# Laying out the 32x32 blocks with their number outermost in the mixers of a hybrid attention layer, with new instruction orders

## The chip, the cores and the metric

The kernel runs on the 8 cores of one Trainium2 chip. The cores hold different blocks of 256 tokens and do not exchange data: each computes the projections of all blocks and the state that its own block needs. The metric is the time of one execution in device microseconds, that of the slowest core.

## The reference

One layer of a bidirectional linear-attention backbone in fp32: 2048 tokens and 256 context tokens, width 1024. After a norm and an input projection, two head groups run a scan in each direction; then come an output projection, a residual, and a SwiGLU. The change is in the first group, the gated delta rule with four heads of 128. Cut to what matters:

```python
lower  = where(strict, (k*beta) @ k.T * decay, 0)       # per chunk and head
system = lower + eye(c)
sol    = triangular_solve(system, [v*beta | k*beta*exp(gc)], lower=True)
u, w   = sol
qk     = (q @ k.T) * decay
def step(s, ...):                                       # chunk after chunk
    v_new = u - w @ s
    o     = q*exp(gc) @ s + qk @ v_new
    s     = s * exp(g_last) + (k*exp(g_last - gc)).T @ v_new
```

The second group, gated linear attention, has a state of its own, decayed for each key channel.

## The kernel before

Three stages follow one another, each a block in which the five engines run their own instruction lists and meet only at semaphores; a stage begins when all engines have ended the one before. `stage_project` makes the projections, `stage_mixers` the scans (550 to 870 us in the profile), `stage_ffn` the output projection and the SwiGLU. The change is in `stage_mixers` alone.

The mixers work in chunks of 128 tokens, eleven steps (0 and 1 the context, 2 to 8 the chain of other blocks, 9 and 10 the own block) in two lanes, d = 0 and d = 1, which hold the two directions, or in the chain the two halves of a block. A step has two parts.

The first does not depend on the state. `gates`, `gate_rows` and `key_products` are TensorE products; `exponentials` and `decays` are ScalarE's; `sums`, `decayed_k` and `system` (L2068) are VectorE's. `system` writes the 128x128 lower triangle of four heads. It is inverted by blocks: `pack` copies the four 32x32 blocks on its diagonal into `blocks_in`, for a group of up to three steps (`GROUPS`: steps 0 to 2, 3 to 5, 6 to 8, 9 and 10) and all heads, 32 blocks in all on 4 x 32 partitions. `turn_blocks` (L2120) turns each 32x32 square with the partitions, so that a partition holds one block, and `solve_steps` (L1177) inverts all blocks of the group at once, in 31 steps of a product and a sum. VectorE does this for the first group, in pieces (`few(k)`) between its other work, and GpSimd for the other three. `turn_solved` (L2127) turns the result back, once by rows and once by columns; `spread` (L1748) copies the blocks of one step and lane into its 128x128 inverse and two helpers. `level_t4`, `level_xy4`, `level_t5` and `level_y5` then fill the rest of the inverse by products on TensorE, with ScalarE's copies (`copy_t4` to `copy_y5`) between them.

The second part is the recurrence: `state_k` (TensorE), `residual` (VectorE), `solve` (TensorE: the inverse times the residual), `new_v` (VectorE), `update_a` (TensorE), `new_state_a` (VectorE). In the chain lane 1 starts from lane 0's new state, and `turn_a` ends the step. `states_b` and `update_b` are the state of the second group; `exponents`, `scores` and `out_b` its output in steps 9 and 10.

The order on every engine is written out by hand, call by call, at the end of its section, and an engine waits in that order. `copy` on ScalarE is an activation with Copy (L1716). Before, a block stands in `blocks_in` with its number innermost:

```python
ins = copy(blocks_in[r, :, u:u + HA], src[r, :, SUB * b:SUB * b + SUB].rearrange("p h c -> p c h"))   # pack_blocks
by_head = lambda x, b: x[blk32(b), :, u:u + HA].rearrange("p c h -> p h c")                           # spread
```

so a `pack` writes, and a `spread` reads, with a step of 32 numbers (128 bytes). Each `pack` is four such copies, each `spread` eight. GpSimd packs the groups 0 and 1, ScalarE the groups 2 and 3.

Of the kernel before, what the change touches and what calls it, by code (L numbers as in the profile page):

```python
# [15 lines left out]

# [20 lines left out]
HA = 4  # L37
# [945 lines left out]
SUB = 32  # L983
# [55 lines left out]
def stage_mixers(nc, t, rec, ext, mod_sums, sel, unit, early, keep, wout_in, sums_halves, sums_in, outb, ends, z, z_in):  # L1039
    dirs = (0, 1)  # L1040
    with ExitStack() as ctx:
# [57 lines left out]
        sysn_done, packed, inv_zero = sem("sysn_done"), sem("packed"), sem("inv_zero")  # L1099
# [153 lines left out]
        def _(pe):  # L1253
# [193 lines left out]
            gates(0, 0)  # L1447
            key_products(0, 0)
            gate_rows(0, 0)
            gates(1, 0)  # L1450
            update_b(0, 0)
            key_products(1, 0)
            gate_rows(1, 0)
            key_products(0, 1)
            gates(0, 1)
            update_b(1, 0)
            gates(1, 1)
            both(gate_rows, 1)
            key_products(1, 1)
            update_b(0, 1)  # L1460
            gates(0, 2)
            update_b(1, 1)
            gates(1, 2)
            gate_rows(0, 2)
            both(key_products, 2)
            gate_rows(1, 2)
# [3 lines left out]
            update_b(0, 2)  # L1470
            gates(1, 3)
            gate_rows(0, 3)
            key_products(1, 3)
            gate_rows(1, 3)
            gates(0, 4)
            update_b(0, 3)
            gates(1, 4)
            key_products(0, 4)
            gate_rows(0, 4)
            key_products(1, 4)  # L1480
            gates(0, 5)
            update_b(1, 3)
            gate_rows(1, 4)
            update_b(0, 4)
            gate_rows(0, 5)
            key_products(0, 5)
            update_b(1, 4)
            gates(1, 5)
            key_products(1, 5)
            gate_rows(1, 5)  # L1490
            both(gates, 6)
            key_products(1, 6)
            level_t4(1, 0)
            update_b(0, 5)
            level_t4(0, 0)
            level_xy4(1, 0)
            update_b(1, 5)
            level_t5(1, 0)
            state_k(0, 0)
            gate_rows(1, 6)  # L1500
            state_k(1, 0)
            level_xy4(0, 0)
            key_products(0, 6)
            level_t5(0, 0)
            gate_rows(0, 6)
            both(level_y5, 0)
            level_t4(1, 1)
            level_t4(0, 1)
            solve(0, 0)
            update_b(0, 6)  # L1510
            update_a(0, 0)
            level_xy4(0, 1)
            solve(1, 0)
            level_xy4(1, 1)
            update_b(1, 6)
            level_t5(0, 1)
            update_a(1, 0)
            level_y5(0, 1)
            state_k(0, 1)
            level_t5(1, 1)  # L1520
            both(gates, 7)
            level_t4(0, 2)
            level_y5(1, 1)
            gate_rows(1, 7)
            state_k(1, 1)
            level_xy4(0, 2)
            key_products(1, 7)
            key_products(0, 7)
            solve(1, 1)
            solve(0, 1)  # L1530
            update_a(1, 1)
            update_a(0, 1)
            level_t4(1, 2)
            gate_rows(0, 7)
            level_t5(0, 2)
            level_xy4(1, 2)
            state_k(0, 2)
            level_y5(0, 2)
            update_b(0, 7)
            level_t5(1, 2)  # L1540
            solve(0, 2)
            key_products(0, 8)
            update_a(0, 2)
            update_b(1, 7)
            key_products(1, 8)
            state_k(1, 2)
            level_y5(1, 2)
            both(gates, 8)
            level_t4(0, 3)
            gate_rows(0, 8)  # L1550
            solve(1, 2)
            gate_rows(1, 8)
            update_a(1, 2)
            level_xy4(0, 3)
            level_t4(1, 3)
            state_k(0, 3)
            key_products(1, 9)
            level_t5(0, 3)
            level_xy4(1, 3)
            level_y5(0, 3)  # L1560
            key_products(0, 9)
            both(update_b, 8)
            level_t4(0, 4)
            solve(0, 3)
            both(gates, 9)
            level_t5(1, 3)
            level_xy4(0, 4)
            update_a(0, 3)
            level_y5(1, 3)
            level_t5(0, 4)  # L1570
            state_k(1, 3)
            solve(1, 3)
            level_y5(0, 4)
            level_t4(1, 4)
            update_a(1, 3)
            level_xy4(1, 4)
            gate_rows(1, 9)
            gate_rows(0, 9)
            state_k(0, 4)
            level_t4(0, 5)  # L1580
            level_t5(1, 4)
            solve(0, 4)
            query_products(0, 9)
            update_a(0, 4)
            level_y5(1, 4)
            level_xy4(0, 5)
            key_products(0, 10)
            state_k(1, 4)
            level_t4(1, 5)
            level_t5(0, 5)  # L1590
            gates(0, 10)
            solve(1, 4)
            query_products(1, 9)
            gate_rows(0, 10)
            key_products(1, 10)
            level_y5(0, 5)
            gates(1, 10)
            update_a(1, 4)
            level_xy4(1, 5)
            gate_rows(1, 10)  # L1600
            state_k(0, 5)
            query_products(0, 10)
            solve(0, 5)
            query_products(1, 10)
            level_t5(1, 5)
            update_a(0, 5)
            level_y5(1, 5)
            state_k(1, 5)
# [1311 lines left out]
```

## Time and profile before

| | us |
|---|---|
| median of 3 runs | 1126.91 (1119.36 to 1132.71) |
| the profiled execution | 1124.5 |
| its span on the slowest core (core 5) | 1122.7 |
| spans of the 8 cores | 1109.5 to 1122.7 |
| ScalarE, VectorE and TensorE busy in the span | 527.1, 631.9, 1003.5 |

The profile is of one execution on its slowest core. A line names the engine, the line of the kernel, the operation, the tiles it writes and reads, how often it ran, and the time of one or of all; in square brackets stands how long the engine had stood still before it and what ended that. Busy shares over the whole span mix three stages with different limits, so the stage is read by stretches.

### The profile page before, as it was taken

Reading aid. Unit: us, or ns where it says so; the run is one execution under the profiler, and the core shown is the slowest. Engines: PE = TensorE matmul, PEld = TensorE weight load, DVE = VectorE, ACT = ScalarE, POOL = GpSimd, SP = SyncE. Lnnn points to the kernel's source line nnn. Section 1 sums busy time; section 2 is a strip of 40 time slices with the busy share of each in tenths; the row PEclk is TensorE's granted clock in tenths of the full one; section 3 lists DMA queues with packets and bytes.
Section 4 is the critical chain, followed back from the end, with each engine's and each line's share of the span. In section 5 each row is a group of like instructions: output and inputs, shape, how many; then the busy total and the mean of one; then the engine's idle time right before and its main releaser. Section 6 shows DMA issues by size and latency. Waiting matters only on the chain. (4 is left out here: it accounts for less than half of the span.)

```text
span 1122.7 us, 19048 instructions; the slowest of 8 cores (1109.5 to 1122.7 us)
## 1 busy us (share of the span) xinstructions
PE 1003.5 (89%) x7266; PEld 880.2 (78%) x7266; DVE 631.9 (56%) x1361; ACT 527.1 (47%) x1110; POOL 221.0 (20%) x344
## 2 busy tenths in 40 slices
PE   5799999999999999979886698978897979999996
PEld 1397989889898898969675587867687539999995
DVE  0385556565555655336187677674566464555554
ACT  0545344343444434164253689878741343444442
POOL 0020202102020120202231480778432000000000
PEclk9898999999999999999897699989899889999998
DMA  9844362525336142455386244211152904455430
GB/s 279 268 130 122 114 185 64 186 62 175 118 119 207 53 175 84 171 179 201 134 253 189 72 133 123 88 57 58 41 178 65 289 29 151 169 184 209 171 131 38
DMA packets 57963, 158.58 MB, mean 141 GB/s; under 512 B 6769, under 2 KB 34193, under 8 KB 51218
## 3 DMA queue, kind: packets, MB, share of 16 engines
q1 hardware_dynamic: 57874, 157.38, 43.1%
q8 instruction: 58, 0.95, 0.3%
q14 instruction: 31, 0.25, 0.1%
HBM read 126.01 MB, written 31.34 MB: 140 GB/s over the span
## 5 line engine op out<-in xcount | busy, mean ns | idle before, releaser
L471 PE MATMUL acc<-h_hi,first_r 128*128 128x256 f32 x640 | 120.9, 289 | 3.6 <-DVE h_lo_r L757 3.6
L478 PE MATMUL acc<-w_hi_r,h_hi 128*128 128x512 f32 (+1 forms) x320 | 115.6, 361 | 0.0
L478 PE MATMUL acc<-w_hi_r,h_lo_r 128*128 128x512 f32 (+1 forms) x320 | 113.7, 355 | 0.0
L478 PE MATMUL acc<-w_lo_r,h_hi 128*128 128x512 f32 (+1 forms) x320 | 113.3, 354 | 0.0
L969 POOL TENSOR_TENSOR sq<-ytmp 128x512 f32<-128x512 f32 x20 | 23.3, 1163 | 425.2 <-ACT ytmp L629 425.2
L471 PEld LDWEIGHTS acc<-h_hi,first_r 128*128 128x128 f32 x640 | 103.3, 197 | 4.0 <-DVE h_lo_r L757 4.0
L2617 PE MATMUL ga<-h_hi,gu_hi 128*128 128x256 f32 x352 | 100.2, 285 | 4.0 <-DVE h_lo_r L2759 4.0
L2617 PE MATMUL ga<-h_lo_r,gu_hi 128*128 128x256 f32 x352 | 100.2, 285 | 0.0
L2617 PE MATMUL ga<-h_hi,first_r 128*128 128x256 f32 x352 | 100.0, 284 | 0.0
L629 ACT ACTIVATE ytmp<-ytmp 128x512 f32<-128x512 f32 x38 | 24.0, 632 | 158.0 <-DVE ytmp L830 158.0
L471 PE MATMUL acc<-h_lo_r,first_r 128*128 128x256 f32 x320 | 92.1, 288 | 0.0
L471 PE MATMUL acc<-h_hi,w_hi_r 128*128 128x256 f32 x320 | 91.6, 286 | 0.0
L471 PE MATMUL acc<-h_hi,w_lo_r 128*128 128x256 f32 x320 | 90.4, 283 | 0.0
L471 PE MATMUL acc<-h_lo_r,w_hi_r 128*128 128x256 f32 x320 | 90.3, 282 | 0.0
L779 DVE SCALAR_TENSOR_TENSOR mod_acc<-mod_w,silu_c,mod_acc 128x256 f32<-128x256 f32 x112 | 54.0, 482 | 36.9 <-DMA mod_w<-w_mod_rest 32.6
L2617 PEld LDWEIGHTS ga<-h_hi,gu_hi 128*128 128x128 f32 x352 | 67.6, 192 | 5.2 <-DVE h_lo_r L2759 4.4
L478 PEld LDWEIGHTS acc<-w_hi_r,h_hi 128*128 128x128 f32 x320 | 61.1, 191 | 11.2 <-issue 4.6
L2617 PEld LDWEIGHTS ga<-h_lo_r,gu_hi 128*128 128x128 f32 x352 | 67.3, 191 | 0.8
L2617 PEld LDWEIGHTS ga<-h_hi,first_r 128*128 128x128 f32 x352 | 67.4, 191 | 0.0
L478 PEld LDWEIGHTS acc<-w_hi_r,h_lo_r 128*128 128x128 f32 x320 | 60.9, 190 | 7.5
L478 PEld LDWEIGHTS acc<-w_lo_r,h_hi 128*128 128x128 f32 x320 | 61.2, 191 | 6.7
L825 DVE TENSOR_SCALAR ytmp<-acc,convc 128x256 f32<-128x256 f32 x76 | 33.2, 478 | 57.5 <-PE acc L471 57.5
(334 smaller groups left out, 2475.3 us busy)
## 6 DMA issues: line engine op xcount, KB each, us to landing
records<-recb SPq DMA_DIRECT2D x9, 2832.0 KB, 11.2
first<-w_gate_up SPq DMA_DIRECT2D x22, 1024.0 KB, 6.1
mod_w<-w_mod_rest SPq DMA_DIRECT2D x128, 128.0 KB, 2.3
rin<-records SPq DMA_DIRECT2D x22, 512.0 KB, 4.0
wd<-w_down SPq DMA_DIRECT2D x22, 512.0 KB, 3.9
w_lo<-w_piece SPq DMA_DIRECT2D x4, 2048.0 KB, 15.2
xt<-x_chain SPq DMA_DIRECT2D x7, 1024.0 KB, 6.6
first<-records SPq DMA_DIRECT2D x22, 256.0 KB, 4.6
```

Of the source, the lines that this page charges most:

```text
L471: mm = pe.matmul(a[:, c * BT:(c + 1) * BT], w[:, k, at], h[:, k, :], start=k == 0 and n == 0, stop=k == KD - 1 and n == 2)
L478: mm = pe.matmul(a[:, 0:GROUP_COLS[g]], h[:, k, tok], w[:, k, :], start=k == 0 and n == 0, stop=k == KD - 1 and n == 2)
L629: act.activation(y, y, ACT.Silu).then_inc(silu_done, 1)
L779: ins = dve.scalar_tensor_tensor(out=acc_c, in0=w, scalar=silu_c[:, 0, k:k + 1], in1=acc_c, op0=ALU.mult, op1=ALU.add)
L825: ins = dve.tensor_scalar(y, u, w, None, ALU.mult)
L969: pool.tensor_tensor(sq[:, i % 2, :], y, y, ALU.mult).then_inc(sq_raw, 1)
L2617: mm = pe.matmul(GA[2 * (f % 2) + m][:, 0:BT], w[:, m, k, :], h[:, k, :], start=k == 0 and n == 0, stop=k == KD - 1 and n == 2)
```

## The change

1. The five 32x32 tiles keep their size, but `blocks_in`, `turned_rows` and `turned_cols` hold the blocks with their number outermost, so that a block's row of 32 numbers is contiguous. `pack` writes and `spread` reads in runs of 32. `blocks` and `solved`, on which the solve works, stay as they were.
2. The turnings on VectorE carry the step in their place: `turn_blocks` reads with it, `turn_solved` writes both of its results with it.
3. The first group's packs of lane 0 go from GpSimd to ScalarE; the semaphore `packed` becomes one for each lane.
4. The orders of TensorE, ScalarE and VectorE are written anew, and two waits of GpSimd follow the split semaphore.

The title that came with the change also says that all spreads are on ScalarE; they are there in both versions.

The diff, cut to the edits outside the orders and the parts of the orders that are spoken of below:

```diff
-        sysn_done, packed, inv_zero = sem("sysn_done"), sem("packed"), sem("inv_zero")
+        sysn_done, packed, inv_zero = sem("sysn_done"), pair("packed"), sem("inv_zero")
...
-                ins = copy(blocks_in[r, :, u:u + HA], src[r, :, SUB * b:SUB * b + SUB].rearrange("p h c -> p c h"))
-            ins.then_inc(packed, 1)
+                ins = copy(blocks_in[r, u:u + HA, :], src[r, :, SUB * b:SUB * b + SUB])
+            ins.then_inc(packed[d], 1)
...
             def pack(d, n):
+                if n == 0:
+                    act.wait_ge(zero_p, 1)
                 wait_to_pack(act, d, n)
...
-                by_head = lambda x, b: x[blk32(b), :, u:u + HA].rearrange("p c h -> p h c")
+                by_head = lambda x, b: x[blk32(b), u:u + HA, :]
...
+            both(exponentials, 0)
+            both(decays, 0)
+            exponentials(0, 1)
+            pack(0, 0)
+            exponentials(1, 1)
             both(decays, 1)
-            both(exponentials, 2)
+            exponentials(0, 2)
+            pack(0, 1)
+            exponentials(1, 2)
             both(decays, 2)
+            pack(0, 2)
...
-                    wait(dve, packed, 2 * q)
+                    wait(dve, packed[1], q)
...
-                dve.wait_ge(packed, 2 * (GROUPS[g][-1] + 1))
+                for d in dirs:
+                    dve.wait_ge(packed[d], GROUPS[g][-1] + 1)
...
-                dve.transpose(blocks[:, :, :].rearrange("p a b -> p (a b)"), blocks_in[:, :, :].rearrange("p a b -> p (a b)")).then_inc(blocks_done, 1)
+                dve.transpose(blocks[:, :, :], blocks_in[:, :, :].rearrange("p u c -> p c u")).then_inc(blocks_done, 1)
...
-                dve.transpose(turned_rows[:, :, :].rearrange("p a b -> p (a b)"), solved[:, :, :].rearrange("p a b -> p (a b)")).then_inc(turned_done, 1)
-                dve.transpose(turned_cols[:, :, :], solved[:, :, :].rearrange("p a b -> p b a")).then_inc(turned_done, 1)
+                dve.transpose(turned_rows[:, :, :].rearrange("p u a -> p a u"), solved[:, :, :]).then_inc(turned_done, 1)
+                dve.transpose(turned_cols[:, :, :].rearrange("p u b -> p b u"), solved[:, :, :].rearrange("p a b -> p b a")).then_inc(turned_done, 1)
...
             turn_blocks(0)
-            few(1)
...
-            few(4)
-            sums(1, 5)
-            few(16)
+            sums(1, 5)
+            few(7)
             sums(0, 5)
+            few(3)
             turn_solved(0)
+            system(0, 5)
+            decayed_k(0, 5)
             system(1, 5)
+            decayed_k(1, 5)
             states_b(4)
-            decayed_k(0, 5)
-            system(0, 5)
-            decayed_k(1, 5)
+            turn_blocks(1)
+            sums(0, 6)
+            load_stays()
             states_b(5)
-            turn_blocks(1)
...
             for n in GROUPS[0]:
-                both(pack, n)
+                pack(1, n)
             for n in GROUPS[1]:
                 both(pack, n)
-            pool.wait_ge(packed, 2 * GROUPS[2][0])
+            for d in dirs:
+                pool.wait_ge(packed[d], GROUPS[2][0])
```

In the new order of VectorE `turn_blocks(2)` also moves behind `new_state_a(0, 3)` (it stood ahead of it), and the 31 solve steps are called as `few` of 4, 2, 7, 4, 4, 7 and 3 (before: 1, 2, 2, 1, 4, 1, 4 and 16). On ScalarE `decays(0, 8)` moves behind `spread(0, 4)`, and `decays(1, 7)` ahead of the last copies of step 2. On TensorE only one of the two `exponents` of step 9 stays ahead of the copies of step 6.

## Rows read from the trace of the kernel before

**Rows 1.** Stretch: us, busy us of PE, PEld, DVE, ACT, POOL; clock, DMA, GB/s.
```profile
624.10:637.00 12.90, 9.87 (x101) 9.01 (x102) 8.27 (x25) 11.78 (x35) 4.40 (x10) 0.60 0.02 3
637.00:680.40 43.40, 40.41 (x457) 36.21 (x456) 30.22 (x91) 38.09 (x110) 33.45 (x62) 1.00 0.49 143
680.40:704.80 24.40, 20.60 (x232) 18.39 (x232) 14.61 (x45) 22.89 (x68) 1.11 (x2) 1.00 0.36 107
704.80:747.50 42.70, 35.39 (x365) 32.08 (x364) 30.15 (x82) 35.16 (x100) 34.77 (x62) 1.00 0.28 82
747.50:795.30 47.80, 40.91 (x427) 33.17 (x428) 28.40 (x65) 37.79 (x100) 37.40 (x65) 0.90 0.19 56
795.30:869.80 74.50, 62.61 (x534) 54.67 (x533) 46.22 (x94) 33.02 (x89) 24.04 (x20) 0.95 0.32 100
```

**Rows 2.** ScalarE's groups by shape, 545 to 875: busy us, mean ns | idle before.
```profile
L1716 ACT ACTIVATE low<-turned_cols 32x128 f32<-32x128 f32 x72 | 30.4, 422 | 0.8
...
L1742 ACT ACTIVATE decay<-decay 128x512 f32<-128x512 f32 x22 | 13.9, 630 | 0.0
...
L1716 ACT ACTIVATE corner<-bank_i 32x128 f32<-32x128 f32 x44 | 11.7, 267 | 5.0 <-PE bank_i L1317 4.3
L1716 ACT ACTIVATE blocks_in<-sring 32x128 f32<-32x128 f32 x24 | 10.2, 423 | 0.3
...
L1835 ACT ACTIVATE outb<-bank_c 128x512 f32<-128x512 f32 x2 | 1.2, 597 | 6.8 <-PE bank_c L1444 6.8
```

**Rows 3.** VectorE's groups by shape, 545 to 875: turnings and first solve step.
```profile
L2137 DVE STREAM_TRANSPOSE turned_cols<-solved 128x1024 f32<-128x1024 f32 x4 | 7.6, 1892 | 0.0
...
L2136 DVE STREAM_TRANSPOSE turned_rows<-solved 128x1024 f32<-128x1024 f32 x4 | 5.0, 1240 | 1.6 <-POOL solved L1190 1.6
L2125 DVE STREAM_TRANSPOSE blocks<-blocks_in 128x1024 f32<-128x1024 f32 x4 | 4.9, 1236 | 2.4 <-ACT blocks_in L1716 2.4
...
L1190 DVE TENSOR_TENSOR solved<-solved,first 128x31 f32<-128x31 f32 x2 | 0.4, 201 | 0.1
L1187 DVE TENSOR_TENSOR first<-blocks,solved 128x31 f32<-128x31 f32 x2 | 0.4, 200 | 0.1
```

**Rows 4.** VectorE's timeline: start us, us, what [idle before <- what ended it].
```profile
592.70 0.16 DVE L2056 COPY gsm<-bank_g 128x4 f32<-128x4 f32 x1 [3.45 <-PE bank_g L1258]
...
623.99 1.09 DVE L2074 SCALAR_TENSOR_TENSOR sring<-bank_k,first,decay 128x128 f32<-128x128 f32 x4
624.99 1.30 DVE L2101 SCALAR_TENSOR_TENSOR state_b<-state_b,gb,bank_c 128x128 f32<-128x128 f32 x4
626.39 0.45 DVE L2110 COPY_PREDICATED first<-sel_mask,state_b 128x256 f32<-128x256 int8 x1
...
634.25 0.60 DVE L2101 SCALAR_TENSOR_TENSOR state_b<-state_b,gb,bank_c 128x128 f32<-128x128 f32 x2 [4.02 <-PE bank_c L1305]
...
635.78 1.24 DVE L2125 STREAM_TRANSPOSE blocks<-blocks_in 128x1024 f32<-128x1024 f32 x1
...
677.34 1.23 DVE L2136 STREAM_TRANSPOSE turned_rows<-solved 128x1024 f32<-128x1024 f32 x1
...
703.58 1.25 DVE L2125 STREAM_TRANSPOSE blocks<-blocks_in 128x1024 f32<-128x1024 f32 x1 [2.39 <-ACT blocks_in L1716]
...
792.23 1.24 DVE L2136 STREAM_TRANSPOSE turned_rows<-solved 128x1024 f32<-128x1024 f32 x1
```

**Rows 5.** GpSimd's timeline, same columns: packs of step 5, ends of two solves.
```profile
628.81 3.60 POOL L1167 COPY blocks_in<-sring 32x128 f32<-32x128 f32 x8 [21.60 <-DVE sring L2074]
...
674.82 0.51 POOL L1190 TENSOR_TENSOR solved<-solved,first 128x31 f32<-128x31 f32 x1
...
704.90 0.25 POOL L1187 TENSOR_TENSOR first<-blocks,solved 128x31 f32<-128x31 f32 x1 [23.30 <-DVE blocks L2125]
...
788.76 0.25 POOL L1190 TENSOR_TENSOR solved<-solved,first 128x31 f32<-128x31 f32 x1
```

**Rows 6.** TensorE's timeline, same columns: the second `level_t4` of step 9.
```profile
802.39 0.77 PE L1317 MATMUL bank_i<-low,ends 128*32 128x32 f32 x14 [1.79 <-ACT low L1716]
```

More of the change, by code:

```diff
@@ L17 @@
+import itertools
 import itertools
@@ L1515, in _ @@
+            level_t5(0, 1)
+            state_k(0, 1)
+            level_y5(0, 1)
             update_b(1, 6)
[L1516 to L1520, printed above, removed]
+            level_y5(1, 1)
+            solve(0, 1)
+            both(key_products, 7)
+            solve(1, 1)
             both(gates, 7)
             level_t4(0, 2)
-            level_y5(1, 1)
+            update_a(1, 1)
             gate_rows(1, 7)
-            state_k(1, 1)
+            update_a(0, 1)
@@ L1877, in _ @@
             copy_y4(0, 1)
+            copy_t5(1, 1)
             copy_t5(0, 1)
+            pack(0, 6)
+            copy_y5(0, 1)
             spread(0, 2)
-            copy_y5(0, 1)
-            copy_t5(1, 1)
-            exponentials(1, 7)
-            copy_t4(0, 2)
             copy_y5(1, 1)
             spread(1, 2)
+            both(exponentials, 7)
+            copy_t4(0, 2)
+            pack(1, 6)
+            decays(1, 7)
             copy_x4(0, 2)
             copy_y4(0, 2)
-            pack(0, 6)
@@ L1905, in _ @@
-            both(exponentials, 8)
+            both(spread, 3)
             copy_t4(0, 3)
-            spread(1, 3)
+            exponentials(1, 8)
+            exponentials(0, 8)
+            copy_y4(0, 3)
+            copy_x4(0, 3)
             decays(1, 8)
-            decays(0, 8)
-            copy_x4(0, 3)
-            copy_y4(0, 3)
-            copy_t4(1, 3)
             copy_t5(0, 3)
             spread(0, 4)
+            copy_y5(0, 3)
+            decays(0, 8)
+            copy_t4(1, 3)
@@ L1915, in _ @@
+            pack(1, 8)
+            copy_x4(1, 3)
             copy_y4(1, 3)
-            copy_y5(0, 3)
             pack(0, 8)
-            copy_t4(0, 4)
-            copy_x4(1, 3)
-            pack(1, 8)
             copy_t5(1, 3)
-            copy_y4(0, 4)
-            pick_back(3)
-            copy_y5(1, 3)
-            copy_x4(0, 4)
-            spread(1, 4)
-            copy_t5(0, 4)
+            spread(1, 4)
+            copy_y5(1, 3)
+            pick_back(3)
+            both(copy_t4, 4)
@@ L1928, in _ @@
+            exponentials(0, 9)
+            copy_x4(0, 4)
+            copy_y4(0, 4)
             exponentials(1, 9)
-            exponentials(0, 9)
-            copy_t4(1, 4)
-            copy_y5(0, 4)
-            spread(0, 5)
             copy_x4(1, 4)
             copy_y4(1, 4)
+            spread(0, 5)
+            both(copy_t5, 4)
             decays(0, 9)
+            both(copy_y5, 4)
+            decays(1, 9)
+            pack(0, 9)
             copy_t4(0, 5)
-            copy_t5(1, 4)
@@ L2221, in _ @@
             decayed_k(0, 0)
-            system(0, 0)
             sums(1, 0)
             decayed_k(1, 0)
+            both(system, 0)
+            sums(0, 1)
             states_b(0)
-            system(1, 0)
-            both(sums, 1)
+            sums(1, 1)
+            decayed_k(0, 1)
+            system(0, 1)
+            decayed_k(1, 1)
             load_masks()
-            decayed_k(0, 1)
-            load_stays()
-            decayed_k(1, 1)
-            both(system, 1)
+            states_b(1)
             sums(0, 2)
-            states_b(1)
+            system(1, 1)
             sums(1, 2)
+            decayed_k(0, 2)
             system(0, 2)
             decayed_k(1, 2)
-            decayed_k(0, 2)
             system(1, 2)
@@ L2299, in _ @@
             new_v(0, 2)
-            decayed_k(1, 7)
-            system(1, 7)
+            turn_solved(1)
             new_state_a(0, 2)
-            turn_solved(1)
             states_b(7)
             residual(1, 2)
-            sums(0, 8)
             new_v(1, 2)
             sums(1, 8)
+            decayed_k(1, 8)
             new_state_a(1, 2)
             turn_a(2)
+            sums(0, 8)
+            residual(0, 3)
             system(1, 8)
-            residual(0, 3)
+            new_v(0, 3)
             system(0, 8)
-            decayed_k(1, 8)
             decayed_k(0, 8)
+            new_state_a(0, 3)
+            turn_blocks(2)
+            residual(1, 3)
             states_b(8)
-            new_v(0, 3)
-            turn_blocks(2)
-            new_state_a(0, 3)
-            residual(1, 3)
             new_v(1, 3)
@@ L2354, in _ @@
             decayed_k(1, 10)
-            decayed_k(0, 10)
+            decayed_products(0, 10)
             residual(0, 6)
```

504 lines of the change are left out of this document (250 added, 254 removed).

## The prediction

> **What bounds the kernel now.** I read the table by stage first: from 624.1 us on the mixers are a row of stretches in which ScalarE is the fullest engine or next to it. It is busy 11.8 of 12.9 us, 38.1 of 43.4, 22.9 of 24.4, 35.2 of 42.7 and 37.8 of 47.8; only in the last stretch, from 795.3 us, does it fall to 33.0 of 74.5 [rows 1]. That share says that ScalarE matters, not that all of it is on the path, so I followed the path by the timelines of VectorE and GpSimd.
>
> The path hangs on four solves of 32x32 blocks. VectorE does the first, ahead of 624.1 us. The second starts on GpSimd when `turn_blocks` ends, at 635.78 + 1.24 = 637.0 us [rows 4], and its last instruction starts at 674.82 us and takes 0.51 [rows 5]: 38.3 us of 62 dependent instructions that the change does not touch. The third runs inside the 42.7 us stretch, the fourth ends at 789.0 us [rows 1, 5]. Between them VectorE turns blocks: `turn_blocks` ahead of a solve, `turn_solved` behind it. So a saving counts only (a) between the end of one solve and the start of the next, (b) where VectorE comes to a finished solve late, and (c) after the fourth. GpSimd's 38 to 40 us hide what ScalarE saves beside them.
>
> Places of kind (a) and (b): after the first solve `turn_blocks` starts only at 635.78, because the block updates of `states_b(5)` before it waited 4.02 us for TensorE [rows 4]. The third turning at 703.58 waited 2.39 us for ScalarE's packs [rows 4]. VectorE came to the second finished solve at 677.34 us, 2 us after GpSimd's end, and to the fourth at 792.23, 3.2 us after it [rows 4, 5].
>
> **The copies on ScalarE.** A `spread` is eight copies of 32x128 that read with a step of 32 numbers, a `pack` four that write so: 422 and 423 ns each [rows 2]. Copies of the same shape that read PSUM in runs of 32 take 267 [rows 2]. The trace has no copy of this shape from SBUF in runs. Bounds: 422 (the step costs nothing) and 267. SBUF as source costs 630 against PSUM's 597 ns at 128x512 [rows 2], some 33 ns more, so I take 300: 0.12 us a copy, 1.0 a spread, 0.5 a pack. Over 22 spreads and the 10 packs that ScalarE has already that is 27 us less; the three new packs add 3 x 4 x 0.30 = 3.6. All spreads are on ScalarE before too, so that part of the title moves nothing. Most of the 23 us lies beside GpSimd's solves and is not counted below. The semaphore `packed` split in two costs nothing, for `turn_blocks` waited for both lanes before; the new wait for `zero_p` is for GpSimd's clearing, which is over before the first system. The DMA queue's order is the old one, and its loads wait for the same events.
>
> **The turnings on VectorE pay.** Four times each: `turn_blocks` now reads with a step, `turned_rows` is written with a step, `turned_cols` is read and written so. With both sides in runs a turning takes 1.24 us, with a stepped read 1.89 [rows 3]. The trace has no turning with a stepped write. Bounds for it: nothing, and twice the read's extra. The nearest row: at 31 columns the first product reads with a step (200 ns), and the first sum reads and writes with it (201) [rows 3], so a stepped write beside a stepped read costs about nothing. I take 0.65 for `blocks`, 0.65 for `turned_rows`, nothing more for `turned_cols`. All lie on the path: 4 x 1.3 = +5.2 us (from 2.6 to 4 x 3.25 = 13).
>
> One rule of the Trainium skill speaks against this half of the change: the page "SBUF — State Buffer", section "Door 1: The DMA port swizzle (why `[64,N]` ≈ `[32,N]`)", says that an access that leaves a 16-byte line pays, so fp32 may step by at most 4. The rows of the copies and of the stepped read agree (422 against 267, 1.89 against 1.24). Read so that each side pays for itself, `turned_cols` would cost 2.5 us, 4 x 0.65 = 2.6 more in all, and the time would be 1114.6 in place of 1112.
>
> **The path, stretch by stretch.**
> Up to the first turning: three packs leave GpSimd for ScalarE. One GpSimd pack is four copies in about 1.8 us (3.60 for eight [rows 5]). It gains at most that once, for the last pack before the turning is lane 1's, still on GpSimd. It loses at most 3 x 1.2 = 3.6, if ScalarE's packs, which wait for `system(0, n)`, hold up the exponentials queued behind them on the path of lane 1. TensorE's and VectorE's new orders finish lane 1's first system earlier and lane 0's later. I take -0.6, which cancels the dearer turning here.
> First solve: VectorE stood still 3.45 us for TensorE's gate rows of step 4 [rows 4]. The new order puts 4, 2, 7, 4, 4, 7 and 3 solve steps into the places where it can wait, where 16 stood at the end. Of 3.45 I take -2.5 (0 to -3.5).
> From `turn_solved(0)` to the second solve, 12.9 us [rows 1]: now `system(0,5)`, `decayed_k`, `system(1,5)`, `decayed_k`, `states_b(4)`, then `turn_blocks(1)`; `states_b(5)` and the sums come after. A system is 1.09; `states_b(4)` is 1.30 and two copies of 0.45 [rows 4]; for a `decayed_k`, two short products, I allow 0.6, half a system. That is 1.1 + 0.6 + 1.1 + 0.6 + 2.2 = 5.6, GpSimd's two packs (1.8 each from 1.1 on) are done by 4.7, and the turning ends 1.25 later: 6.9 in place of 12.9, -6.0 (0, if a product is late and `states_b(4)` waits as its successor did, to -6.5).
> Second solve: 38.3 stays. ScalarE's work until lane 0's step 2 is lighter by six spreads and two packs (7 us), heavier by one gate decay of lane 1 that moves ahead, so VectorE comes at about the time of the now earlier end: -1 of its 2 us (+5 to -2).
> To the third turning, 24.4 us with ScalarE 94% busy: three spreads and two packs lie in it, 3.0 + 1.0 = 4.0 us. `turn_blocks(2)` now stands behind `new_state_a(0,3)`, which takes some back: -2.9 (0 to -4).
> Third solve: VectorE's work of steps 3 to 5 loses six spreads and five packs from ScalarE's queue and shifts with the solve: 0.
> Fourth solve: the 3.2 us by which VectorE came late go, since spreads of steps 6 and 7 and one of TensorE's two exponent products leave the way: -3.2 (0 to -3.2).
> After it, 74.5 us: TensorE waited 1.79 us for a spread of step 9 [rows 6], and four spreads lie here (4 us); most of the tail is TensorE and VectorE in turn. -2.5 (+2 to -4).
> Sum: -0.6 - 2.5 - 6.0 - 1.0 - 2.9 - 3.2 - 2.5 = -18.7, and +5.2 for the turnings: -13.5. The stretches overlap a little (an earlier second solve makes VectorE the later one), for which I give back 1: -12.5. Behind the mixers nothing changes, and the last stage starts when all engines are through. Against this execution's own 1124.5 us: 1112. The median of the runs shown, 1126.9, is 0.2% above it.
>
> **The rivals.**
> The copies stay at 422 (the price is of SBUF to SBUF on 32 partitions, not of the step). Then the terms of ScalarE (2.9, 3.2, 2.5) go, and the second solve's earlier start is lost as VectorE still reaches its end at the old pace (6.0 + 1.0): -0.6 - 2.5 + 5.2 = +2, 1126. For it: no contiguous SBUF copy of this shape is shown. Against it: 630 to 597 at 512 columns. The same side is reached if the first group's packs block ScalarE (+3.6 in place of -0.6) and only half of -6 comes: -12.5 + 4.2 + 3 = -5, 1119. Together 0.32.
> Slower: the stepped write. Twelve turnings are on the path; the gains are 17.7 us with the 1 given back, so the change loses as soon as a turning costs 1.5 us more than before, and at +2.5 us each, three times the 1.24 of today for `blocks` and `turned_rows`, it is 30 - 17.7 = +12, 1137. For it: no row of a turning that writes so. Against it: 201 to 200 ns, and a stepped write on ScalarE that costs what a stepped read does (423, 422). 0.12.
> More: the orders take the whole of VectorE's waits, ScalarE's 4 us count in full before the third turning and in the tail, and a `turned_rows` written with a step costs nothing: 12.5 + 1 + 1.1 + 1.5 + 2.6 + 1 = 20, 1105 or below. Against it: GpSimd's solves do not shrink. 0.14.
> Forecast, 1106 to 1115: 0.42.
>
> **How the numbers follow.** About 1% is what a measurement of this kernel can tell from no change: 11 us, 1113 to 1136 around 1124.5. The forecast lies just beyond that edge, so some of its 0.42 falls inside: faster 0.50 (0.14 and most of the forecast), same 0.38, slower 0.12. The predicted time is 1112. Below, the range goes to 1101, the rich case with a little more; above to 1126, the case of dear copies; what is left out is most of the 0.12 and a little at the bottom.
>
> **What would show it.** In the changed profile the copies `invT<-turned_rows` and `blocks_in<-sring` near 300 ns on ScalarE; `blocks` and `turned_rows` near 1.9 us; the second solve's first instruction at about 7 us after `turn_solved(0)` in place of 13; GpSimd's longest wait for `blocks` (23.3 us before [rows 5]) about 2 to 3 us shorter; no idle time of VectorE before `turn_solved(3)` but a short one on GpSimd. The forecast is wrong if copies stay above 380 ns, if a turning takes over 2.7 us, or if `turn_solved(1)` follows GpSimd's end by more than 4 us.

## The result and the profile after

The median of 19 runs is 1115.05 us, beside 1124.15 us of 19 runs of the kernel before on the same chip; the ratio is 0.9925 (95% interval 0.9903 to 0.9948), some 8.4 us. In some executions, and on the chips of the experiments in many, the cores of one die show a lower granted TensorE clock outside the mixers and take some per cent longer: the ratio leaves these out, and the experiments are compared by the measure below. The profiled execution took 1115.7 us with a span of 1113.9 on its slowest core, core 0. The forecast of 1112 us, range 1101 to 1126, holds it. The change, 0.75%, stays inside the 1% that the forecast took as the least that can be told from none; over 19 runs the interval does tell it from none.

A second measure is used below, since most of the 1115 us is not touched: the length of the mixers, from VectorE's first instruction of `stage_mixers` (the clearing of `run_a`) to its first of the next stage, on the mean of the eight cores. It was 318.6 us before (316.9 to 320.4 by core) and is 310.4 (307.1 to 313.5): 8.2 us less, so within this the whole change lies in the mixers. It is read from one execution of each kernel; the changed kernel gave 309.7 us on another chip.

The stretches of the mixers, cut at the same events as in [rows 1] (ends of `turn_solved(0)`, `turn_blocks(1)`, `turn_solved(1)`, `turn_blocks(2)`, `turn_solved(2)`, `turn_solved(3)`), core 0 of the changed kernel:

```profile
621.30:628.30 7.00, 6.67 (x65) 5.94 (x66) 6.77 (x20) 6.44 (x25) 3.68 (x10) 0.73 0.89 332
628.30:670.70 42.40, 41.00 (x489) 37.52 (x488) 33.20 (x94) 35.51 (x119) 33.66 (x62) 1.00 0.46 145
670.70:693.20 22.50, 20.29 (x226) 17.93 (x225) 15.30 (x48) 20.20 (x70) 1.11 (x2) 1.00 0.27 85
693.20:736.80 43.60, 36.61 (x388) 33.36 (x386) 31.99 (x85) 29.64 (x99) 35.10 (x62) 0.97 0.32 98
736.80:786.10 49.30, 42.66 (x428) 34.00 (x428) 29.42 (x64) 32.29 (x100) 38.01 (x65) 0.89 0.17 55
786.10:861.50 75.40, 65.80 (x533) 57.01 (x533) 46.64 (x94) 29.54 (x90) 23.36 (x19) 0.91 0.28 98
```

12.9 us became 7.0, 24.4 became 22.5, the rest is within 1.5 us of before. ScalarE, the fullest engine or next to it before, now has 2.6 to 5.5 us less to do in each stretch (the forecast's rows are of core 5, the slowest before; these are of core 0, the slowest now).

The groups by shape of the changed kernel, ScalarE, VectorE and GpSimd, columns as in [rows 2, 3]:

```profile
L1720 ACT ACTIVATE low<-turned_cols 32x128 f32<-32x128 f32 x72 | 22.2, 308 | 0.8
L1720 ACT ACTIVATE invT<-turned_rows 32x128 f32<-32x128 f32 x40 | 12.3, 307 | 6.2 <-DVE turned_cols L2147 5.6
L1720 ACT ACTIVATE corner<-bank_i 32x128 f32<-32x128 f32 x44 | 11.7, 267 | 2.9 <-PE bank_i L1318 2.2
L1720 ACT ACTIVATE blocks_in<-sring 32x128 f32<-32x128 f32 x32 | 9.8, 306 | 0.8 <-DVE sring L2083 0.4
...
L2146 DVE STREAM_TRANSPOSE turned_rows<-solved 128x1024 f32<-128x1024 f32 x4 | 7.8, 1946 | 2.3 <-POOL solved L1191 2.3
L2135 DVE STREAM_TRANSPOSE blocks<-blocks_in 128x1024 f32<-128x1024 f32 x4 | 7.8, 1942 | 0.0
L2147 DVE STREAM_TRANSPOSE turned_cols<-solved 128x1024 f32<-128x1024 f32 x4 | 7.7, 1936 | 0.0
...
L1168 POOL COPY blocks_in<-sring 32x128 f32<-32x128 f32 x16 | 5.0, 312 | 33.2 <-DVE sring L2083 32.6
```

A copy in runs takes 307 ns (422 before [rows 2], 300 forecast). `turned_rows` and `blocks` take 1.94 us (1.24 before [rows 3]), `turned_cols` 1.94 (1.89).

The two timelines that the forecast followed, VectorE's and GpSimd's, core 0, columns as in [rows 4, 5]:

```profile
610.72 0.16 DVE L2065 COPY gsm<-bank_g 128x4 f32<-128x4 f32 x1 [4.41 <-PE bank_g L1259]
...
624.21 1.29 DVE L2110 SCALAR_TENSOR_TENSOR state_b<-state_b,gb,bank_c 128x128 f32<-128x128 f32 x4
...
626.43 1.94 DVE L2135 STREAM_TRANSPOSE blocks<-blocks_in 128x1024 f32<-128x1024 f32 x1
...
634.81 2.16 DVE L2160 SCALAR_TENSOR_TENSOR resid<-bank_c,first,rin 128x128 f32<-128x128 f32 x8 [0.49 <-PE bank_c L1259]
...
666.93 1.98 DVE L2146 STREAM_TRANSPOSE turned_rows<-solved 128x1024 f32<-128x1024 f32 x1
...
782.42 1.97 DVE L2146 STREAM_TRANSPOSE turned_rows<-solved 128x1024 f32<-128x1024 f32 x1
...
628.46 0.25 POOL L1188 TENSOR_TENSOR first<-blocks,solved 128x31 f32<-128x31 f32 x1 [1.92 <-DVE blocks L2135]
...
666.65 0.25 POOL L1191 TENSOR_TENSOR solved<-solved,first 128x31 f32<-128x31 f32 x1
...
693.30 0.25 POOL L1188 TENSOR_TENSOR first<-blocks,solved 128x31 f32<-128x31 f32 x1 [21.30 <-DVE blocks L2135]
...
778.95 0.25 POOL L1191 TENSOR_TENSOR solved<-solved,first 128x31 f32<-128x31 f32 x1
```

`turn_blocks(1)` starts 5.1 us after the end of `turn_solved(0)` at 621.30 (11.7 before), and GpSimd's longest wait for `blocks` fell from 23.3 [rows 5] to 21.3 us: two of the signs that the forecast named. VectorE comes to the second solve at the moment GpSimd ends it (666.90 and 666.93), where it was 2 us late. To the fourth it still comes 3.2 us late (779.20 and 782.42), as before [rows 4, 5]. Over the eight cores: to the second solve it was 1.8 to 2.9 us late before; now it is in time within 0.5 us on five cores and 2.3 to 3.1 us late on three. To the fourth it was 1.4 to 3.3 us late (2.2 on the mean), and core 5, from which the forecast read, is the largest of them; now it is 2.5 to 3.3 us late on six cores and not late on two.

By stretch, on the mean of the eight cores, us (S: from the stage's start to `turn_blocks(0)`; solve 1 to 4: from the end of `turn_blocks` to `turned_rows`; gap: from the end of `turn_solved(0)` to `turn_blocks(1)`; third turning: from the end of `turn_solved(1)` to `turn_blocks(2)`; tail: after `turn_solved(3)`). The kernels below `after` are those of the experiments.

| kernel | mixers | S | solve 1 | gap | solve 2 | third turning | solve 3 | solve 4 | tail |
|---|---|---|---|---|---|---|---|---|---|
| before | 318.6 | 31.8 | 37.8 | 11.7 | 40.6 | 23.3 | 39.7 | 41.6 | 74.2 |
| after | 310.4 | 28.7 | 37.1 | 5.1 | 39.6 | 20.7 | 39.9 | 41.6 | 73.9 |
| layout alone | 313.4 | 33.5 | 35.5 | 9.0 | 38.6 | 22.0 | 39.2 | 40.0 | 72.2 |
| orders alone | 326.2 | 28.5 | 38.2 | 5.6 | 44.0 | 25.7 | 40.6 | 47.1 | 78.4 |
| before, turning moved | 318.0 | 32.7 | 36.5 | 8.4 | 44.0 | 23.3 | 39.7 | 41.5 | 73.9 |
| layout, turning moved | 316.3 | 32.7 | 36.3 | 7.5 | 43.0 | 22.5 | 39.2 | 40.0 | 71.6 |
| after, turning back | 319.2 | 28.7 | 35.8 | 13.5 | 38.4 | 22.2 | 39.8 | 42.3 | 75.0 |
| after, packs on GpSimd | 308.6 | 28.4 | 36.9 | 5.1 | 39.2 | 20.6 | 39.9 | 41.6 | 73.3 |
| after, new layout in `turned_cols` only | 314.4 | 28.9 | 37.2 | 5.3 | 41.9 | 24.2 | 39.8 | 44.0 | 74.4 |
| after, late orders of before | 305.8 | 28.6 | 36.7 | 5.1 | 39.2 | 20.5 | 39.7 | 40.0 | 72.2 |
| after again | 309.7 | 28.6 | 36.9 | 5.1 | 39.8 | 20.7 | 39.9 | 41.4 | 73.8 |

The turnings themselves are not in these columns. They cost 4 x (0.71 + 0.71 + 0.04) = 5.8 us more than before.

### The profile page after: what moved, and what is told of

It reads as the page before. It is cut to its first block and busy times, and to the rows that moved or that the text cites. A ratio compares the mean times of both kernels' runs of the same rounds, so it can differ in the third digit from the quotient of the medians.

```text
span 1113.9 us, 19051 instructions; the slowest of 8 cores (1102.6 to 1113.9 us)
## 1 busy us (share of the span) xinstructions
PE 1008.2 (91%) x7266; PEld 881.5 (79%) x7266; DVE 637.1 (57%) x1361; ACT 505.5 (45%) x1122; POOL 212.4 (19%) x332
## 5 line engine op out<-in xcount | busy, mean ns | idle before, releaser
L970 POOL TENSOR_TENSOR sq<-ytmp 128x512 f32<-128x512 f32 x20 | 23.3, 1164 | 423.8 <-ACT ytmp L630 423.8
```

The source lines that it names most:

```text
L970: pool.tensor_tensor(sq[:, i % 2, :], y, y, ALU.mult).then_inc(sq_raw, 1)
```

## Experiments

How far the length of the mixers can be trusted: in the layout alone it is 313.6 us on the four cores at a median clock of 0.888 over the whole execution and 313.2 on the four at 0.944, and the changed kernel has 310.4 on one chip and 309.7 on another. But each length is of one execution, and in the kernels that begin with the old orders the column S alone differs by up to 5 us from core to core (31.1 to 32.7 before, 31.4 to 36.3 in the layout alone). A difference of 1 or 2 us in the whole mixers of two such kernels is therefore not told from none.

**Layout and orders apart.** The kernel before with the new layout and nothing else, and the changed kernel with the old layout:

```diff
-                ins = copy(blocks_in[r, :, u:u + HA], src[r, :, SUB * b:SUB * b + SUB].rearrange("p h c -> p c h"))
+                ins = copy(blocks_in[r, u:u + HA, :], src[r, :, SUB * b:SUB * b + SUB])
...
-                by_head = lambda x, b: x[blk32(b), :, u:u + HA].rearrange("p c h -> p h c")
+                by_head = lambda x, b: x[blk32(b), u:u + HA, :]
```

(and the three turnings as in the change; in the second kernel all of it the other way).

> The kernel before with the new layout of the blocks alone: packs and spreads in runs, turnings stepped, every order and the first group's packs as they were. If the orders made the gain: ScalarE's copies fall from 422 to about 307 ns, but the turnings give back about 1.4 us four times, and turn_blocks(1) still starts 11.7 us behind turn_solved(0); the time is within 3 us of the kernel before (0 to +3, since the two last terms, the third turning and the tail, bring 3 to 5 us and the turnings cost 5.6). If the copies made the gain: 6 to 10 us faster than before, as the changed kernel is.

> The changed kernel with the old layout put back: new orders on all engines and the first group's packs of lane 0 on ScalarE, but copies that step (422 ns) and turnings that are as cheap as before. If the orders made the gain: 5 to 8 us faster than the kernel before, with turn_blocks(1) about 5 us behind turn_solved(0). If the copies made it: within 2 us of the kernel before.

Measured: 313.4 us of mixers for the layout alone (1168.27 us against 1174.97, medians), 326.2 for the orders alone (1181.49). My theory, that the orders made the gain, fell; the other expectation was not met either, for 5.2 us is less than the 6 to 10 of the change, and the orders alone were expected within 2 us of before. The layout is worth 5.2 us on the old orders and 15.8 on the new ones; the orders cost 7.6 us with the old copies and gain 3.0 with the new. GpSimd's and VectorE's rows of the orders alone, core 4, show where dear copies hit:

```profile
672.28 1.23 DVE L2146 STREAM_TRANSPOSE turned_rows<-solved 128x1024 f32<-128x1024 f32 x1
...
795.65 1.24 DVE L2146 STREAM_TRANSPOSE turned_rows<-solved 128x1024 f32<-128x1024 f32 x1
...
664.02 0.25 POOL L1191 TENSOR_TENSOR solved<-solved,first 128x31 f32<-128x31 f32 x1
...
787.28 0.25 POOL L1191 TENSOR_TENSOR solved<-solved,first 128x31 f32<-128x31 f32 x1
```

VectorE comes 8.0 us late to the second solve (664.27 to 672.28) and 8.1 to the fourth (on the mean of the cores 6.3 and 7.7). The gap is 6.2 us shorter than before, nearly as short as in the changed kernel, and on the mean of the cores the second `turned_rows` follows `turn_solved(0)` only 2.7 us earlier.

**One move of the orders alone.** `turn_blocks(1)` ahead of `states_b(5)`, in the kernel before, and in it with the new layout; and the reverse in the changed kernel, where `sums(0, 6)` and `load_stays` stand between the two and `states_b(5)` goes ahead of all three:

```diff
-            states_b(5)
             turn_blocks(1)
+            states_b(5)
```

> The kernel before with two lines of VectorE's order exchanged: turn_blocks(1) ahead of states_b(5). If the gap between the first and the second solve is on the path, as the forecast had it: the gap falls from 11.7 us to 7 or less and the time by 4 to 6 us. If VectorE or ScalarE, not the solve, ends the stretch after it: the gap falls as much, but the second turn_solved comes as long after the first as before, and the time stays within 1.5 us of the kernel before.

> The kernel before with two edits, the new layout and turn_blocks(1) ahead of states_b(5); all other orders and the first group's packs as they were. The mixers took 318.6 us on the mean of the cores before, 313.4 with the layout alone, 318.0 with the exchange alone. If the exchange pays only once the copies are cheap: the gap between the first and the second solve falls by 2 to 3 us from 9.0, the second stretch keeps its 38.5, and the mixers take 310.5 to 311.5, less than the sum of the two single edits (312.8) by over 1 us. If the rest of the new orders is what pays: 312.5 or more.

> The changed kernel with turn_blocks(1) put back behind states_b(5). The stretch from turn_solved(0) to turn_blocks(1) grows from 5.1 us to 8 to 9, as it is with the layout alone. If the second solve's start is on the path now that the copies are cheap: the mixers take 2 to 4 us longer than in the changed kernel. If VectorE and ScalarE end that stretch, as the exchange in the kernel before showed (3.3 us gained ahead of the second solve, 3.2 lost behind it): the second turn_solved comes at the same time after the first, within 1 us, and so does the end.

Measured: -0.6 us on the kernel before, +2.9 on the layout, and in the changed kernel taking the move back costs 9.5 (319.2 against 309.7 of `after again` on the same chip; its time against before is then 0.9982, interval 0.9930 to 1.0034). So the gap alone decides nothing on the old orders, with either layout, and much more than expected on the new ones: there it grew by 8.4 us, not by 3 to 4. On the old orders it fell by 3.3 us with the old copies and by 1.5 with the new ones, and not to the 5.1 of the changed kernel, for `turn_blocks(1)` now waited for GpSimd's packs (3.07 us in the row at 631.25); in the changed kernel `system(0, 5)` stands earlier. VectorE and GpSimd in the kernel before with the move, core 5:

```profile
631.25 1.25 DVE L2125 STREAM_TRANSPOSE blocks<-blocks_in 128x1024 f32<-128x1024 f32 x1 [3.07 <-POOL blocks_in L1167]
...
637.53 2.16 DVE L2150 SCALAR_TENSOR_TENSOR resid<-bank_c,first,rin 128x128 f32<-128x128 f32 x8 [2.81 <-PE bank_c L1258]
...
677.05 1.24 DVE L2136 STREAM_TRANSPOSE turned_rows<-solved 128x1024 f32<-128x1024 f32 x1
...
670.81 0.31 POOL L1190 TENSOR_TENSOR solved<-solved,first 128x31 f32<-128x31 f32 x1
```

in the layout with the move, core 5:

```profile
655.02 2.16 DVE L2150 SCALAR_TENSOR_TENSOR resid<-bank_c,first,rin 128x128 f32<-128x128 f32 x8 [3.00 <-PE bank_c L1258]
...
693.59 1.96 DVE L2136 STREAM_TRANSPOSE turned_rows<-solved 128x1024 f32<-128x1024 f32 x1
...
688.12 0.25 POOL L1190 TENSOR_TENSOR solved<-solved,first 128x31 f32<-128x31 f32 x1
...
650.43 1.96 PE L1258 MATMUL bank_c<-run_a,kring 128*128 128x128 f32 x8 [2.11 <-DVE state_b L2101]
```

and in the changed kernel with the move taken back, core 5:

```profile
643.48 0.61 DVE L2110 SCALAR_TENSOR_TENSOR state_b<-state_b,gb,bank_c 128x128 f32<-128x128 f32 x2 [4.16 <-PE bank_c L1306]
...
647.23 2.15 DVE L2160 SCALAR_TENSOR_TENSOR resid<-bank_c,first,rin 128x128 f32<-128x128 f32 x8
...
685.28 1.90 DVE L2146 STREAM_TRANSPOSE turned_rows<-solved 128x1024 f32<-128x1024 f32 x1 [6.70 <-POOL solved L1191]
```

From the end of `turn_solved(0)` two chains run to the second `turn_solved`, and the later one counts. One goes by `turn_blocks(1)` through GpSimd's solve. The other goes by `states_b(5)`, behind which TensorE's `state_k(0, 0)` waits (2.11 us for `state_b` at 650.43), to the first residual and from there through VectorE's own list. In us from the end of `turn_solved(0)`, mean of the eight cores (start of the first residual; end of the last instruction of VectorE, and of GpSimd's solve, ahead of the second `turned_rows`; its start, which can lie 0.1 us before an end):

| kernel | first residual | VectorE is there | GpSimd is there | `turned_rows` |
|---|---|---|---|---|
| before | 14.1 | 53.6 | 51.2 | 53.5 |
| before, turning moved | 14.2 | 53.7 | 48.2 | 53.6 |
| layout alone | 10.9 | 49.6 | 49.3 | 49.5 |
| layout, turning moved | 13.9 | 52.5 | 48.0 | 52.4 |
| orders alone | 15.3 | 50.9 | 44.6 | 50.8 |
| after, turning back | 15.7 | 47.0 | 53.8 | 53.8 |
| after | 14.4 | 46.6 | 45.6 | 46.7 |

The move shortens GpSimd's chain by 3.0 us in the kernel before and by 1.3 with the layout, but in both VectorE's is the later one, and that comes 0.1 and 2.9 us later. VectorE's list from the first residual on takes 39.5 us before, 38.7 with the layout, 35.6 with the new orders and dear copies, 32.1 with both. Only with both is GpSimd's chain, once the move is taken back, the later one, by 6.6 to 7.4 us on every core. There the move brings the second `turned_rows` 7.1 us earlier; the rest of the 8.4 us by which it shortens the gap is lost mostly on the three cores on which VectorE is then the later one again. Of the 9.5 us of the whole mixers some 2 lie elsewhere and were not followed. By this table the change gained 6.8 us up to the second `turned_rows`: the layout alone gives 4.0 of them, the orders alone 2.7, and what the move gives depends on both.

**Half of the layout.** The changed kernel with the new layout for `turned_cols` alone (`pack`, `turn_blocks` and `turned_rows` as in the kernel before):

> The changed kernel with the new layout for turned_cols alone; blocks_in and turned_rows have the old one. Half of the spreads' copies are then cheap (about 307 ns) and the other half and the packs 422; the turnings of blocks and turned_rows take 1.24 us again and turned_cols stays near 1.9, because it was stepped on one side already. If the turnings are on the path and the copies mostly hidden: 2 to 5 us faster than the changed kernel. If the copies are what counts: 1 to 4 us slower than the changed kernel.

```diff
-                by_head = lambda x, b: x[blk32(b), u:u + HA, :]
+                by_head = lambda x, b: x[blk32(b), u:u + HA, :] if x is turned_cols else x[blk32(b), :, u:u + HA].rearrange("p c h -> p h c")
```

Measured 314.4 us, 4.7 more than `after again`. The turnings of `blocks` and `turned_rows` were back at 1.24 us, which saves 5.6; so, if the turnings count in full, the dearer half of the copies cost about 10. The copies are what counts.

**The packs of the first group.** Lane 0's three packs back on GpSimd:

```diff
-            pack(0, 0)
...
-                pack(1, n)
+                both(pack, n)
```

> The changed kernel with the first group's packs of lane 0 back on GpSimd. If those packs shortened the way to the first turning: it starts 1 to 3 us later (three packs of four copies, 312 ns each on GpSimd, 1.2 us a pack, the last of them on the path at most with one or two). If TensorE's and VectorE's new orders did it: it starts within 0.5 us of the changed kernel's 28 to 29.7 us.

Measured: S is 28.4 us, 28.6 in `after again`, and the mixers 308.6 against 309.7. The moved packs bring nothing that is seen, and the layout alone does not shorten the start (33.5), so the new orders shortened it, as the second theory has it; ScalarE's order of exponentials and decays is new there as well, and the three engines were not tried apart.

**The late orders.** The changed kernel up to the third `turn_solved`, with the orders of the kernel before on TensorE, ScalarE and VectorE from there on (cut behind `update_a(1, 5)`, `spread(1, 6)` and `turn_solved(2)`):

> The changed kernel up to the third turn_solved, and from there on (steps 6 to 10) all three engines' orders as in the kernel before. With the layout alone the fourth stretch took 39.9 to 40.1 us and the rest after it 70.4 to 73.6, against 40.2 to 42.8 and 71.0 to 75.5 in the changed kernel. If the late part of the new orders is what gave nothing back there: 2 to 4 us faster than the changed kernel, the fourth turning no later than GpSimd's end by 1 us. If the state in which the early part leaves the engines decides it: within 1 us of the changed kernel.

> The changed kernel itself on the chip of the other three: the mixers take the same 307 to 313.5 us on each core, and it is 6 to 11 us faster than the kernel before, whatever the chip's clock outside the mixers; the others are compared with this one.

Measured: the changed kernel's mixers repeat (309.7 us, by core 306.2 to 313.8), but by whole times on this chip it is 0.9967 of the kernel before (0.9896 to 1.0037), some 4 us and not told from none, where 6 to 11 were expected. With the late orders of before it is 305.8 us of mixers, 4.0 less than `after again`, 12.8 less than before; the times are 0.9868 of the kernel before (0.9798 to 0.9937). The two intervals overlap, so by whole times these two are not told apart. The fourth solve's stretch is 39.9 to 40.2 us on all cores, and VectorE now waits for GpSimd (core 2):

```profile
766.65 1.97 DVE L2179 STREAM_TRANSPOSE turned_rows<-solved 128x1024 f32<-128x1024 f32 x1 [2.04 <-POOL solved L1191]
...
766.36 0.25 POOL L1191 TENSOR_TENSOR solved<-solved,first 128x31 f32<-128x31 f32 x1
```

The late half of the new orders, then, gave back 1.4 us in the fourth stretch and 1.5 in the tail; the other 1.1 of the 4.0 us lie ahead of the cut, where the two kernels have the same orders, and show what two executions differ by. On this version two more edits were tried: `blocks_in` in its old layout, and `turn_blocks(3)` directly behind `turn_solved(2)`.

```diff
             turn_solved(2)
-            residual(1, 5)
             turn_blocks(3)
+            residual(1, 5)
```

> The changed kernel with the late orders of the kernel before, and blocks_in in its old layout: packs write with a step again (about 423 ns a copy in place of 307), turn_blocks takes 1.24 us in place of 1.94. If turn_blocks' 0.7 us count four times in full and the packs are hidden: the mixers take 303 us on the mean of the cores, 2.8 less than the 305.8 with the new layout. If the packs end the way to the first three turnings (1.8 us more for four packs): 306 to 309.

> The changed kernel with the late orders of the kernel before, and turn_blocks(3) directly behind turn_solved(2), ahead of residual(1,5). The fourth solve starts 0.9 us earlier. If GpSimd's third and fourth solve are the path there (39.9 to 40.1 us from one turning to the next with the late orders of before): the fourth turned rows come 0.9 us earlier after the third and the mixers take 304.9 us on the mean of the cores. If the recurrence of steps 5 to 7 on TensorE and VectorE is the path: VectorE comes late again and the end stays at 305.8 within 0.5 us, or moves back by the 1.9 us that residual(1,5) is held up.

The first took 307.3 us of mixers (1.5 more: the packs outweigh four turnings that are 0.7 cheaper), the second 305.1 (0.7 less, which is no more than the cores differ). There the solve started 1.0 us earlier and the turned rows came 0.7 later, so VectorE is again the later one. Their times, 0.9862 (0.9766 to 0.9959) and 0.9844 (0.9745 to 0.9943) of the kernel before, can't be told from each other. No kernel here was measurably better than the one with the late orders of before.

**Two copies that wait behind a spread.** In the changed kernel TensorE stood still for a `copy_t5` that ScalarE had put behind `spread(1, 8)`:

```profile
764.10 1.26 ACT L1720 ACTIVATE invT<-turned_rows 32x128 f32<-32x128 f32 x4
765.38 1.26 ACT L1720 ACTIVATE low<-turned_cols 32x128 f32<-32x128 f32 x4
766.67 0.64 ACT L1720 ACTIVATE corner<-bank_i 64x256 f32<-64x256 f32 x2
...
767.10 0.68 PE L1348 MATMUL bank_i<-invT_odd,corner 128*64 128x64 f32 x8 [1.76 <-ACT corner L1720]
```

```diff
-            spread(0, 7)
             copy_y5(0, 6)
+            spread(0, 7)
...
-            spread(1, 8)
             copy_t5(1, 7)
             copy_t5(0, 8)
+            spread(1, 8)
```

> The changed kernel with two moves in ScalarE's order alone: spread(0, 7) behind copy_y5(0, 6), and spread(1, 8) behind copy_t5(1, 7) and copy_t5(0, 8). In the changed kernel TensorE stood still 1.76 us at 767.10 for the second of these copies, ahead of solve(0, 7), and VectorE came 3.2 us late to the fourth solve. If these two places are what the late orders cost there: the stretch from turn_blocks(3) to the fourth turned rows falls from 41.4 to 41.8 us on the mean of the cores to 40.0 to 40.5, as with the late orders of the kernel before (40.0), and VectorE stands still before it or nearly so. If the cost lies in TensorE's or VectorE's late orders: it stays above 41 us.

Measured: 42.2 us, and VectorE still does not wait before the fourth `turned_rows`. The wait was real and its removal brought nothing, so these two places are not the cause; core 1 of the changed kernel has the same wait (1.77 us) and VectorE comes in time there. Whether TensorE's or VectorE's late order is, was not tried apart.

## Why the forecast held, and which of its steps failed

The time lies 3 us above the forecast, and the change is two thirds of the one forecast; the terms are further off. Forecast and measured, us, mean of the cores:

| term | forecast | measured |
|---|---|---|
| up to the first turning | -0.6 | -3.1 |
| first solve | -2.5 | -0.7 |
| gap | -6.0 | -6.6 |
| second solve | -1.0 | -1.0 |
| third turning | -2.9 | -2.5 |
| third solve | 0 | +0.3 |
| fourth solve | -3.2 | +0.1 |
| tail | -2.5 | -0.2 |
| turnings | +5.2 | +5.8 |
| overlap | +1 | |
| sum | -12.5 | -7.9 (mixers as a whole: -8.2) |

Prices held. "I take 300" for a copy was 307. A turning with a stepped side was taken at 0.65 us more and cost 0.71, and `turned_cols`, stepped on both sides, only 0.04 more than on one. That each side pays for itself, which would have made `turned_cols` 2.5 us, is not what the trace shows (1.94). The Trainium skill's page "SBUF — State Buffer" (section "Door 1: The DMA port swizzle (why `[64,N]` ≈ `[32,N]`)") has it that an access which leaves a 16-byte line pays. The trace agrees: the same copies took 422 ns with the step and 307 in runs.

The gap and the second solve held: -6.6 and -1.0 for -6.0 and -1.0. The forecast's rival of dear copies said that the second solve's earlier start is lost as VectorE "still reaches its end at the old pace". The moved turning showed just that, the orders alone in part (2.7 of 6.2 us came through). But the price of dear copies was too low. By the forecast's terms the orders alone would be at -0.6 - 2.5 = -3.1 us (the rival's +2 without the turnings' 5.2); they are at +7.6. Up to the second `turned_rows` they gain 5.5 us, and behind it they lose 13.1: the third turning, the third and fourth solve and the tail grow by 2.5, 0.9, 5.5 and 4.2 us. "Most of the 23 us lies beside GpSimd's solves and is not counted below" was the sentence that failed: under the new orders the copies are in VectorE's chain beside the solve, whose list from the first residual on takes 35.6 us with dear copies and 32.1 with cheap ones. Under the old orders the same copies are worth 0.8 us there (39.5 to 38.7).

Four terms failed in size. "It gains at most that once": the start gained 3.1, from the new orders and not from the packs, which the forecast weighed. "Of 3.45 I take -2.5": the wait moved on, and the first solve gained 0.7; VectorE now stands 4.41 us for the gate rows of step 5 (row at 610.72). "The 3.2 us by which VectorE came late go": they were read on the core where they are longest, and on six of eight cores they stayed, with the late orders the change brought; with those of the kernel before they went. "-2.5" for the tail came on three cores (71.0, 71.0 and 72.3 us against 74.5 on the same cores before), and was lost on the five others, where TensorE's clock fell (75.3 to 75.5; below). The last three were too rich by 7.4 us and the start too poor by 2.5, which cancel in part. That the sum is nearer than its parts is luck.

The idea that a turning's extra lies on the path four times was not shown by a run that takes it away alone: cheaper `turn_blocks` came with dearer packs and lost.

## What to carry to other kernels

An earlier start of a hidden solve is worth nothing until the engine that must pick up its result gets there earlier too: write down both chains from the last common event before and after the edit, and price the edit by the later one. A layout that makes one engine's copies cheaper is best tried with and without the new order; here neither half had the gain of both. And an order written anew should be tried by halves, since its good part can carry a bad one: here the kernel with the layout and the early half alone had mixers 12.8 us shorter than before, and the late half took some 3 us back.

## What the runs showed of the chip

One and the same kernel, in one execution, has a tail of 71.0 us on some cores and up to 75.5 on others, and TensorE's granted clock goes with it. The first 30 us after `turn_solved(3)` in the changed kernel, core 0 and core 5:

```profile
786.20:816.20 30.00, 25.31 (x253) 22.28 (x254) 15.29 (x38) 21.45 (x67) 15.84 (x13) 0.83 0.12 36
```

```profile
782.20:812.20 30.00, 25.43 (x282) 22.43 (x282) 17.58 (x44) 22.23 (x70) 15.84 (x13) 0.94 0.12 36
```

TensorE is busy as long on both, and core 5 has done 29 more products; its tail is 71.0 us to core 0's 75.3. By core the tail is 71.0, 71.0 and 72.3 us where the clock of this stretch is 0.94, and 75.3 to 75.5 on the five cores where it is 0.83. In slices of 5 us core 0 shows where the clock falls to its lower level, 1.2 of 2.4 GHz, for part of a slice:

```profile
800.00:805.00 5.00, 2.92 (x30) 2.65 (x31) 3.25 (x4) 3.62 (x11) 4.92 (x4) 0.75 0.33 108
805.00:810.00 5.00, 5.00 (x37) 4.30 (x36) 1.82 (x7) 0.84 (x4) 4.94 (x6) 0.57 0.00 0
```

The same products of the two cores, core 0 and then core 5:

```profile
803.60 2.05 PE L1259 MATMUL bank_c<-saved_fwd,kring 128*128 128x128 f32 x8 [0.42 <-DVE saved_fwd L2192]
...
807.19 2.08 PE L1259 MATMUL bank_c<-run_a,kring 128*128 128x128 f32 x8
...
814.16 1.02 PE L1414 MATMUL bank_i<-first 128*128 128x512 f32 x2
```

```profile
799.39 1.13 PE L1259 MATMUL bank_c<-saved_fwd,kring 128*128 128x128 f32 x8 [0.67 <-DVE saved_fwd L2192]
...
801.42 1.16 PE L1259 MATMUL bank_c<-run_a,kring 128*128 128x128 f32 x8
...
807.42 1.02 PE L1414 MATMUL bank_i<-first 128*128 128x512 f32 x2
```

Eight products take 2.05 and 2.08 us at the lower clock and 1.13 and 1.16 on core 5. The last row comes 28.0 us after the end of `turn_solved(3)` on core 0 and 25.2 on core 5, so 2.7 of the 4.3 us are lost by then. TensorE had stood idle for 2 of 5 us ahead of the fall on core 0. But core 5 stood idle in the same places about as long and kept its clock there, so such a wait alone does not bring the clock down; what decides it these rows do not show. The fourth stretch, from `turn_solved(2)` to the end of `turn_solved(3)`, shows the same: the solve in it takes 40.2 and 40.4 us on the two cores with a clock of 0.95, and 41.7 to 42.8 on the six with 0.89 to 0.91. With the late orders of the kernel before the clock there is 0.92 to 0.95 and the solve takes 39.9 to 40.2 us on every core. A wait in this part costs more than its own length where the clock falls behind it; that the orders cause the lower clock, and not the other way round, is argued here from the rows and not shown by an experiment.

GpSimd's copies fell as ScalarE's did, from 432 ns on the mean to 312 ns (3.60 us for the eight of step 5 before [rows 5]); the forecast had counted no gain there.
